# Moving the spread of the softmax inverses, the low halves of the attention results and the split of w_out between engines

### Which function is being tuned?

```python
p = jnp.exp(s - m[..., None])
denom = jnp.sum(p, axis=-1)
if sink is not None:
    denom = denom + jnp.exp(sink_f - m)
o = jnp.einsum('nhrbqk,nhbkd->nhrbqd', p, vb.astype(jnp.float32)) / denom[..., None]
...
x = x + jnp.concatenate([out_a, out_b], axis=-1) @ w_out[i]
hf = rms_norm(x, ffn_norm_g[i])
x = x + moe_ffn(hf, w_router[i], b_router[i], w1[i], b1[i], w2[i], b2[i])
```

### What does the change do?

ScalarE instead of VectorE spreads the inverses; it does so at the third unit of the next group. The turn of the inverses, their copy and the multiplication come one pair of units later, and the turn of the last group's inverses stands ahead of the last product with v. VectorE inverts the last group's sums inside its loop. GpSimd instead of VectorE makes the low halves of the results, in a written order among its bias tables and the low parts of w_out. ScalarE makes the high parts of w_out in the groups 3 to 6 instead of 4 to 7.

```diff
--- before.py
+++ after.py
@@ -316,11 +316,10 @@
 
             return w_lo[:, c, :] if c < 2 else wout_hi_last[:, c - 2, :]
 
-        def wout_split(it, j):
-
-            hi = (wout_hi_last if j else w_lo)[:, bass.ds(it - 2, 1), :]
-            return (ap.rearrange("p a n -> p (a n)") for ap in
-                    (hi, raw[:, bass.ds(it + 2 * j, 1), :], w_lo[:, bass.ds(it + 2 * j, 1), :]))
+        def wout_split(c):
+
+            it, j = c // 2, c % 2
+            return (wout_hi_last if j else w_lo)[:, it, :], raw[:, 2 + it + 2 * j, :]
 
 
         def paired(b, ap):
@@ -508,15 +507,34 @@
             bias_tables("a", 1, 1)
             head_factors(3)
             pool.wait_ge(qkt_turned, 13)
-            for it in (2, 3):
-                for s in range(2):
-                    bias_tables("b", it, s)
-            for c in range(4):
+            def att_low(g):
+                pool.wait_ge(att_hi_done, g + 1)
+                pool.tensor_tensor(att_lo[g][:, :], att[g % 4][:, :], xt_hi[:, g, :].bitcast(F32), ALU.subtract
+                                   ).then_inc(att_lo_done, 1)
+
+            def wout_low(c):
                 it, j = 2 + c // 2, c % 2
                 low = it + 2 * j
                 hi = (wout_hi_last if j else w_lo)[:, it - 2, :]
                 pool.wait_ge(wout_hi_done, 4 * (c + 1))
                 pool.tensor_tensor(w_lo[:, low, :], raw[:, low, :], hi.bitcast(F32), ALU.subtract).then_inc(wout_lo_done, 1)
+
+            bias_tables("b", 2, 0)
+            bias_tables("b", 2, 1)
+            att_low(0)
+            att_low(1)
+            att_low(2)
+            bias_tables("b", 3, 0)
+            att_low(3)
+            bias_tables("b", 3, 1)
+            att_low(4)
+            wout_low(0)
+            wout_low(1)
+            att_low(5)
+            wout_low(2)
+            att_low(6)
+            wout_low(3)
+            att_low(7)
             for t in range(NT):
                 pool.wait_ge(var_1, t + 1)
                 pool.tensor_tensor(stat[:, 8 + t:9 + t], stat[:, 4 + t:5 + t], half_pow[:, 0:1], ALU.pow
@@ -670,6 +688,15 @@
                 act.activation(sink_e[:, 8 * s:8 * s + 8], sink_d[:, 8 * s:8 * s + 8], ACT.Exp
                                ).then_inc(sink_e_ready, 1)
 
+            def spread(g):
+
+                act.wait_ge(recip_ready, g + 1)
+                if g >= 4:
+                    act.wait_ge(att_lo_done, g - 3)
+                act.activation(att[g % 4][:, :].rearrange("p (u d) -> p u d", d=HD),
+                               recip[:, 8 * (g % 2):8 * (g % 2) + 8].unsqueeze(2).to_broadcast([P, 8, HD]), ACT.Copy
+                               ).then_inc(recip_spread, 1)
+
             def copy_recip(g):
                 act.wait_ge(recip_turned, g + 1)
                 act.activation(inverse[:, :], bank(5), ACT.Copy).then_inc(recip_copied, 1)
@@ -693,16 +720,20 @@
                     copy_unit(kind, it, u)
                 if kind == "a" and u % UN == 5:
                     sink_exp(it, u // UN)
-                if n >= UN and u % UN == 3:
+                if n >= UN and u % UN == 2:
+                    spread(n // UN - 1)
+                if n >= UN and u % UN == 5:
                     copy_recip(n // UN - 1)
-                if n >= UN and u % UN == 6:
+                if n >= UN and u % UN == 7:
                     att_high(n // UN - 1)
-                if kind == "b" and u % 2 == 1:
-                    hi, loaded, _lo = wout_split(it, u // 8)
-                    piece = slice((u // 2) % 4 * 512, ((u // 2) % 4 + 1) * 512)
+                if 24 <= n < 56 and n % 2 == 1:
+                    c, m = (n - 24) // 8, (n - 24) // 2 % 4
+                    hi, loaded = wout_split(c)
+                    piece = slice(m * 512, (m + 1) * 512)
                     act.wait_ge(wout_in, 48)
                     act.activation(hi[:, piece], loaded[:, piece], ACT.Copy).then_inc(wout_hi_done, 1)
 
+            spread(NP - 1)
             copy_recip(NP - 1)
             att_high(NP - 1)
             act.wait_ge(bias_in, 64)
@@ -1010,23 +1041,11 @@
                     dve.wait_ge(den_ready, it * 2 + s + 1)
                 dve.reciprocal(recip[:, u8], den[:, u8]).then_inc(recip_ready, 1)
 
-            def spread(g):
-
-                dve.wait_ge(recip_ready, g + 1)
-                dve.tensor_copy(att[g % 4][:, :].rearrange("p (u d) -> p u d", d=HD),
-                                recip[:, 8 * (g % 2):8 * (g % 2) + 8].unsqueeze(2).to_broadcast([P, 8, HD])
-                                ).then_inc(recip_spread, 1)
-
             def normalise(g):
 
                 dve.wait_ge(pv_done, g + 1)
                 dve.wait_ge(recip_copied, g + 1)
                 dve.tensor_tensor(att[g % 4][:, :], bank(6 + g % 2), inverse[:, :], ALU.mult).then_inc(o_read, 1)
-
-            def att_low(g):
-                dve.wait_ge(att_hi_done, g + 1)
-                dve.tensor_tensor(att_lo[g][:, :], att[g % 4][:, :], xt_hi[:, g, :].bitcast(F32), ALU.subtract
-                                  ).then_inc(att_lo_done, 1)
 
             def softmax_part(n):
                 kind, it, u = "a" if n < 32 else "b", n // 16, n % 16
@@ -1050,16 +1069,11 @@
                 if g >= 0:
                     if u % UN == 1:
                         invert("a" if g < 4 else "b", g // 2, g % 2)
-                    elif u % UN == 2:
-                        spread(g)
-                    elif u % UN == 4:
+                    elif u % UN == 6:
                         normalise(g)
-                    elif u % UN == 7:
-                        att_low(g)
-            invert("b", 3, 1)
-            spread(NP - 1)
+                if n == 4 * 16 - 2:
+                    invert("b", 3, 1)
             normalise(NP - 1)
-            att_low(NP - 1)
 
             dve.wait_ge(bias_split_hi, 1)
             for q in (1, 3):
@@ -1485,8 +1499,8 @@
                 pe.wait_ge(exp_done, it * 16 + u + 1)
                 pe.wait_ge(pt_copied[u % 2], it * 8 + u // 2 + 1)
                 n = it * 8 + u // 2
-                if u % 2 == 1 and n % 4 == 2 and n >= 6:
-                    pe.wait_ge(recip_copied, (n - 2) // 4)
+                if u % 2 == 1 and n % 4 == 3 and n >= 7:
+                    pe.wait_ge(recip_copied, (n - 3) // 4)
                 for k in range(k1 - k0):
                     last = pe.transpose(bank(4 + u % 2)[:, k * P:(k + 1) * P], probs[:, u % 4, k * P:(k + 1) * P],
                                         ident[:, :])
@@ -1532,12 +1546,12 @@
                 turn(kind, it, 2 * p + 1)
                 if n + 2 < 4 * 8:
                     score_pair(*pair(n + 2))
-                if n >= 5 and n % 4 == 1:
+                if n >= 6 and n % 4 == 2:
                     turn_recip(n // 4 - 1, n + 2)
                 if n >= 1:
                     values(*pair(n - 1))
+            turn_recip(NP - 1, 4 * NP + 1)
             values("b", 3, 7)
-            turn_recip(NP - 1, 4 * NP + 1)
 
 
             pe.wait_ge(scores_read, NP * UN + 16)
```

### What did one profiled run look like?

How to read it: one execution, slowest core, us unless ns; L and a number is a source line. 1 busy time by engine, 2 the same in 40 slices (tenths; PEclk the granted TensorE clock), 3 DMA queues, 4 the chain that set the end, 5 groups by cost and what they waited for, 6 DMA issues and landing times. The chain is left out here.

```text
span 1462.3 us, 20828 instructions
## 1 busy us (share of the span) xinstructions
PE 1421.0 (97%) x7108; PEld 1135.1 (78%) x7108; DVE 1247.7 (85%) x1248; ACT 1002.1 (69%) x863; POOL 244.6 (17%) x153
## 2 busy tenths in 40 slices
PE   8999989799999999999999999999999999999997
PEld 7886657676888888888878888888888888888885
DVE  6656774588999999999999999999999999999994
ACT  6436761345777777777777777777777777777773
POOL 2455351110110100101001111111001010010101
PEclk9999999889999999999999999999999999999999
DMA  7104005196999999999999999999999999999991
GB/s 278 58 0 116 1 2 201 56 370 246 393 392 387 374 370 383 372 383 375 378 382 377 378 369 379 382 376 381 369 374 376 378 375 382 377 378 379 374 360 34
DMA packets 121841, 450.34 MB, mean 308 GB/s; under 512 B 9056, under 2 KB 10096, under 8 KB 121808
## 3 DMA queue, kind: packets, MB, share of 16 engines
q1 hardware_dynamic: 113808, 421.84, 75.6%
q0 software_dynamic: 7392, 25.96, 8.1%
q10 hardware_dynamic: 608, 2.11, 0.4%
HBM read 433.09 MB, written 16.78 MB: 308 GB/s over the span
## 5 line engine op out<-in xcount | busy, mean ns | idle before, releaser
L1279 DVE TENSOR_TENSOR w_lo<-w,w_hi 128x2048 fp32r<-128x2048 f32 x384 | 858.8, 2282 | 20.2 <-ACT w_hi L753 20.1
L753 ACT ACTIVATE w_hi<-w 128x2048 fp32r<-128x2048 f32 x384 | 713.8, 1908 | 51.9 <-PE ps L1655 51.3
L1655 PE MATMUL ps<-w_hi,x_hi 128*128 128x512 f32 x1040 | 336.9, 405 | 2.6 <-DVE x_lo L1289 2.4
L1655 PE MATMUL ps<-w_lo,x_hi 128*128 128x512 f32 x1040 | 323.8, 393 | 0.0
L1655 PE MATMUL ps<-w_hi,x_lo 128*128 128x512 f32 x1040 | 322.5, 391 | 0.0
L1655 PEld LDWEIGHTS ps<-w_lo,x_hi 128*128 128x128 f32 x1040 | 196.7, 189 | 43.4
L1655 PEld LDWEIGHTS ps<-w_hi,x_lo 128*128 128x128 f32 x1040 | 196.3, 189 | 43.0
L1655 PEld LDWEIGHTS ps<-w_hi,x_hi 128*128 128x128 f32 x1040 | 186.8, 190 | 47.0 <-issue 13.3
L547 POOL DMA_INDIRECT out<-y_tok,s_idx x32 | 100.9, 3152 | 452.8 <-POOLq L546 452.8
L1655 PE MATMUL ps<-w_hi,act_hi 128*128 128x512 f32 x496 | 154.7, 393 | 1.4 <-issue 1.4
L1655 PE MATMUL ps<-w_hi,act_lo 128*128 128x512 f32 x496 | 154.4, 393 | 0.0
(11 more groups left out here) (260 smaller groups left out, 1425.6 us busy)
## 6 DMA issues: line engine op xcount, KB each, us to landing
w<-in_w SPq DMA_DIRECT2D x384, 1024.0 KB, 7.8
raw<-in_w_in SPq DMA_DIRECT2D x8, 1024.0 KB, 9.0
acc<-in_x SPq DMA_DIRECT2D x4, 512.0 KB, 5.3
raw<-in_w_out SPq DMA_DIRECT2D x2, 1024.0 KB, 10.5
raw<-in_w_out SPq DMA_DIRECT2D x1, 2048.0 KB, 17.4
hf_rows<-hf ACTq DMA_DIRECT2D x4, 512.0 KB, 2.6
out<-acc SPq DMA_DIRECT2D x4, 512.0 KB, 3.1
raw<-in_w_in SPq DMA_DIRECT2D x2, 512.0 KB, 8.6
```

The source lines that it names most:

```text
L753: act.activation(w_hi[slot(i, c) % HR][:, :], ring[slot(i, c)][:, :], ACT.Copy).then_inc(hi_done, 1)
L1279: dve.tensor_tensor(w_lo_at[slot(i, c)][:, :], at_c[:, :], w_hi[slot(i, c) % HR][:, :].bitcast(F32), ALU.subtract).then_inc(lo_done, 1)
L1655: last = pe.matmul(bank(b), lhs[:, k, :], rhs[:, cols], start=(begin and j == 0 and m == 0), stop=(end and j == len(pieces) - 1 and m == 2))
```

### How long did it take before?

| what | value |
|---|---|
| time, median of three (lowest, highest) | 1462.42 us (1460.66, 1464.42) |
| profiled execution: time, span | 1464.21 us, 1462.3 us |
| busy over the span: PE, DVE, ACT, POOL | 1421.0, 1247.7, 1002.1, 244.6 us |
| busy in 145 to 157 us (banded): PE, DVE, ACT, POOL | 11.60, 9.23, 8.55, 0.00 of 12 |
| busy in 170 to 185 us (dilated): PE, DVE, ACT, POOL | 14.99, 10.58, 12.96, 11.01 of 15 |
| busy in 185 to 200 us: PE, DVE, ACT, POOL; granted PE clock | 11.87, 11.31, 9.06, 12.93 of 15; 0.77 |
| busy in 212 to 227 us: PE, DVE, ACT, POOL; granted PE clock | 10.82, 9.34, 6.38, 4.50 of 15; 0.78 |

### What happened to the run time?

Run time stayed within half a per cent, down by 0.19%.

The changed kernel takes 1461.03 us (median of 20 executions, 1459.07 to 1462.93) against 1463.36 us for the kernel before on the same chips: a ratio of 0.9981, 95% interval 0.9975 to 0.9987. That is 2.3 us less between the medians and 2.8 us less by the ratio. Forecast were 7.5 us less. The profiled execution took 1461.54 us, its span 1459.7 us.

The account below looks back on a forecast made before the run. TensorE was taken as full in the attention except where stretched spreads stall it. Stalls give 7.7 us; the projection, then waiting for GpSimd, starts 7.5 us earlier: 1462.4 - 7.5 = 1454.9 us, range 1450 to 1460.

Parts of the forecast that it names:

- the stalls: Dilated groups of the attention: TensorE idles where VectorE's spread stretches; removing this gives 5.5 plus 2.2, 7.7 us.
- VectorE's copies are held by GpSimd, and moving them removes the stalls: Attention: spreads of 2.58 to 4.50 us end as GpSimd's w_out subtractions end; off VectorE, the stretches should vanish.
- the second stall: Attention, VectorE's spread at 208.18 us, 2.58 us long: its removal was to give 2.2 us more.
- The groups keep their length: Attention groups: ScalarE gains 0.6 us a group, 0.5 us allowed; VectorE's relief of 1.1 us a group may offset it.
- The wait for GpSimd ahead of the projection: Before the projection: GpSimd's last w_out subtraction stands behind group 6's low half, done near 215.7 us; about 4 us idle.
- The clock ahead of the projection: TensorE before the projection: about 4 us of idle time left there keeps its low clock as before.
- The trace's gain is the time's gain: Behind the projection: experts and their loads start earlier by the same 7.5 us, so the time falls from 1462.4 to 1454.9.
- The strongest way to no gain: Dilated groups: ScalarE becomes the limit, eight groups lose 0.6 to 1 us each, 1462 us results; same time given 0.10.

Follow-up runs that it names:

- the second trace: The changed kernel run once more with its source unchanged, traced again: 1460.84 us, 0.9980 of the kernel before.

### Why was the prediction wrong in size?

The main cause of the measured gain: VectorE's spread of the inverses no longer stands still behind GpSimd's subtractions of w_out (2.6 to 4.5 us in three copies). The attention's 64 units of scores show it: from unit 52, just ahead of the first long copy, to the last unit it took 23.73 us before and 17.03 us after, 6.7 us less. Two parts of the change do this. ScalarE makes the spread, and GpSimd begins its subtractions later. With the spread back on VectorE and all else as changed, one copy of 3.81 us came back and the piece took 19.54 us, yet the kernel took 1461.59 us, 0.9981 of before like the changed kernel.

The steps that failed are two terms of the sum. Forecast were 7.7 us from the stalls, nothing net from the groups of units and 0.2 us lost ahead of the projection, 7.5 us in all. The traces show 6.7 us from the stalls, 1.6 us lost in the groups and 0.4 us ahead of the projection: 4.75 us less from the first score to the projection. The medians show 2.3 us, and for that last difference no step is shown.

- **VectorE's copies are held by GpSimd, and moving them removes the stalls: right, but the second stall was sized too large.** Forecast were 5.5 us for the first and 2.2 us for the second; measured were 5.4 and 1.3. The 2.2 us were what the copy took beyond its usual 0.42 us, but TensorE waited only 1.54 us there. In the first, TensorE waited 3.13 us, and behind the wait its granted clock was 0.50 (from 195 to 199 us), the lower of its two levels, where a turn took 1.97 instead of 1.09 us; so the stall cost more than its wait.
- **The groups keep their length: wrong, and the largest step that missed in the trace.** The forecast allowed 0.5 us for ScalarE's extra work and set VectorE's relief against it, so that nothing was left in the sum. Unit 52 came 70.23 us behind the first instead of 68.66, 1.6 us more. The engine of the spread is not the reason: with the spread back on VectorE and the rest as changed it came at 70.26. The early split of w_out is 0.5 us of it (69.76 with the split as late as before): a piece of it on ScalarE stands ahead of a copy for which TensorE waits 0.48 us. The remaining 1.1 us are in all kernels with the later turn; the low halves are on GpSimd in these too, and no run parts the two. The trace shows one wait of a new kind there, 0.64 us of TensorE for ScalarE's copy of the inverses at 160.56, which shares a PSUM bank with the turns of the odd units. That this wait is a part of the 1.1 us was not tested, and the rest stays open.
- **The later turn was not weighed at all.** The forecast weighed ScalarE's spread by the time that it takes on that engine, not by when it is ready for TensorE. It is hidden only with the later turn. Moved alone, with the turn where it was, the spread made TensorE wait 7.3 us in eight places, and the kernel took 1463.07 us, 0.9985 of before. The changed kernel with only the turn put back took 1463.21 us, 0.9997 of before, against 1460.84 us with the later turn on the same chip.
- **The wait for GpSimd ahead of the projection: right.** Forecast were about 4 us of idle TensorE and 11.5 us from the last score to the projection (215.7 less 204.2); measured were 3.7 and 11.63. A low half of the results takes 1.28 us, not the 1.1 us estimated from a quarter of 4.5. The Trainium skill, page "GPSIMD Engine Reference", section "3.1 Elementwise — side-by-side cycle accounting", gives GpSimd 1.96 times VectorE's time for an addition of two fp32 tensors of 2048 elements. For the subtraction of 512 elements the traces show 1.28 against 0.69 us, 1.85 times. This wait, which the forecast took as given, was the largest that was left: with the last low part exchanged with group 6's low half in GpSimd's order, the piece took 7.84 us and the kernel 1456.17 us, 0.9947 of before (0.9930 to 0.9964).
- **The clock ahead of the projection.** The forecast kept it low as before, and it stayed below full speed: 0.89 and, in the second trace, 0.89 again from 212 to 227 us, against 0.78 before. In the exchanged order, without the idle time, it was 1.00; but it was 1.00 too in the one trace with the split as late as before, which had 3.2 us of idle time there, so the idle time alone does not settle it.
- **The trace's gain is the time's gain: not borne out.** 4.75 us in the trace stand against 2.3 us between the medians (1.9 to 3.7 us by the interval). In the profiled execution of the changed kernel the attention started 1.9 us later by a lower clock at 10 to 20 us, which is chance, and what lies behind the projection's start took 1239.4 us against 1239.2; so the span fell by 2.6 us. In the second trace it fell by 4.9 us, but that execution was the fastest of its ten. Over the eight traces the piece behind the projection's start varies from 1237.4 to 1240.6 us. Traces of single executions cannot size the gain to better than 2 or 3 us, and where the rest of the 4.75 us went stays open.

The strongest way to no gain was half right: ScalarE did not become the limit by its load, but its spread came too late for TensorE where the turn was not moved with it.

### What carries over to other kernels?

When work goes from one engine to a later place on another, move its consumer as well, and look which of the two parts brings the gain: here the spread moved alone made TensorE wait 7.3 us and gave 0.9985 of before, and the change without the later turn gave 0.9997, where the whole change gave 0.9981. In a written order on an engine that feeds the next stage, put what waits for nothing ahead of what waits: one exchange on GpSimd was worth more than the rest of the change. When a trace is used to size a gain of a few microseconds, take a second trace of the same kernel first; the start of this stage moved by 2.5 us between executions, and the length of what follows it by 3.2 us.

### What did the runs show of the hardware?

A copy within SBUF on VectorE that starts while GpSimd subtracts two SBUF tiles lasts until that subtraction ends, and about 0.3 us more: 3.81 us from 204.81, to 208.62, against an end at 208.33; 0.83 and 0.82 us beside the short subtractions. When VectorE is first, GpSimd gives way: in the kernel with the spread moved alone, VectorE's subtraction of two SBUF tiles at 176.75 kept its 0.69 us, and GpSimd's addition that started at 176.79 took 2.60 us instead of 2.09:

```profile
176.75 0.69 DVE L1033 TENSOR_TENSOR att_lo<-att,xt_hi 128x512 fp32r<-128x512 f32 x1
```

```profile
172.11 2.09 POOL L496 TENSOR_TENSOR table_b<-table_b,logs 128x896 f32<-128x896 f32 x1
...
176.79 2.60 POOL L496 TENSOR_TENSOR table_b<-table_b,logs 128x896 f32<-128x896 f32 x1
```

GpSimd's multiplication of a tile by a scalar for each partition holds VectorE far less, in the kernel before. A copy within SBUF that began inside one took 0.53 us, and a subtraction of two SBUF tiles inside another kept its 0.69 us:

```profile
132.92 0.53 DVE L1016 COPY att<-recip 128x512 f32<-128x512 f32 x1
...
172.63 0.69 DVE L1028 TENSOR_TENSOR att_lo<-att,xt_hi 128x512 fp32r<-128x512 f32 x1
```

```profile
132.17 2.52 POOL L494 TENSOR_SCALAR table_b<-dist,nslope 128x896 f32<-128x896 f32 x1
...
170.93 2.53 POOL L494 TENSOR_SCALAR table_b<-dist,nslope 128x896 f32<-128x896 f32 x1
```
